# Cached rotary keys rotated on GpSimd before their transposition, and half of the page loads begun by SyncE

**Trace summary.** How to read it: one execution, slowest core, us unless ns; L and a number is a source line. 1 busy time by engine, 2 the same in 40 slices (tenths; PEclk the granted TensorE clock), 3 DMA queues, 4 the chain that set the end, 5 groups by cost and what they waited for, 6 DMA issues and landing times.

```text
span 1257.2 us, 23960 instructions
## 1 busy us (share of the span) xinstructions
PE 1208.9 (96%) x9212; PEld 1086.8 (86%) x9212; DVE 800.7 (64%) x1347; ACT 511.8 (41%) x925; POOL 198.2 (16%) x342
## 2 busy tenths in 40 slices
PE   6999999979999899999999999999899999999998
PEld 6987867769997799999999777777699969999998
DVE  6677675765774776654556857756667567766442
ACT  5232433253352455643432324233444334665331
POOL 2252422410000000000012723334000000000000
PEclk9999999989999999999999999999899999999999
DMA  9635764743579545554574556558346793545552
GB/s 369 223 84 159 232 185 146 233 170 134 180 295 371 204 179 180 173 196 169 191 257 180 158 166 196 164 167 285 114 160 235 302 393 113 199 169 190 178 181 89
DMA packets 76913, 250.40 MB, mean 199 GB/s; under 512 B 11473, under 2 KB 46625, under 8 KB 56449
## 3 DMA queue, kind: packets, MB, share of 16 engines
q1 hardware_dynamic: 61408, 197.22, 44.4%
q0 software_dynamic: 13424, 45.47, 11.1%
q10 hardware_dynamic: 1968, 6.18, 1.2%
HBM read 241.60 MB, written 7.46 MB: 198 GB/s over the span
## 4 chain that ended last, share of the span: by engine, by line
PE 79%; DVE 7%; DMA 5%; issue 4%; ACT 3%; PEld 1%; POOL 0%; POOLq 0%; SPq 0%; DVEq 0%; ACTq 0%; PEldq 0%
PE ps L1491 50%; PE ps L1500 19%; DMA ring<-in_units 3%; DMA big<-in_pages 2%; PE ps L1771 2%; DVE ring_r L786 1%; PE ps L1934 1%; PEld ps L1491 1%; DVE ssn L1128 1%; PE ps L1730 1%; PE ps L1731 1%; ACT big_r L466 1%; DVE rB L809 1%; DVE xg_r L802 1%; ACT qkA L466 1%
## 5 line engine op out<-in xcount | busy, mean ns | idle before, releaser
L1491 PE MATMUL ps<-qkA_r,ring_r 128*128 128x264 f32 x880 | 251.2, 285 | 0.0
L1500 PE MATMUL ps<-wuq_b,latT 128*128 128x260 f32 x1024 | 249.3, 394 | 1.1 <-ACT sc L466 0.9
L1500 PEld LDWEIGHTS ps<-wuq_b,latT 128*128 128x128 f32 x1024 | 192.7, 194 | 46.6 <-issue 14.6
L387 POOL DMA_DIRECT2D big<-in_pages x256 | 138.4, 541 | 213.2 <-DVEq L750 182.7
L1491 PEld LDWEIGHTS ps<-qkA_r,ring_r 128*128 128x128 f32 x880 | 167.2, 190 | 0.0
L1491 PE MATMUL ps<-big_r,ring_r 128*128 128x264 f32 x512 | 145.5, 284 | 0.0
L786 DVE TENSOR_TENSOR ring_r<-ring,latT_r 128x2048 fp32r<-128x2048 f32 x41 | 94.0, 2292 | 55.0 <-ACT latT_r L466 54.2
L466 ACT ACTIVATE latT_r<-ring 128x2048 fp32r<-128x2048 f32 (+1 forms) x43 | 80.7, 1876 | 105.0 <-DMA ring<-in_units 105.0
L466 ACT ACTIVATE qkA<-ps 128x512 f32<-128x512 f32 x86 | 51.0, 593 | 150.6 <-PE ps L1500 139.9
L1491 PE MATMUL ps<-xg_r,latT_r 128*128 128x264 f32 (+1 forms) x384 | 109.8, 286 | 0.0
L1128 DVE TENSOR_REDUCE ssn<-qkA 128x8 f32<-128x512 f32 x86 | 59.0, 686 | 70.2 <-ACT qkA L466 65.6
(11 more groups left out here) (378 smaller groups left out, 2881.7 us busy)
## 6 DMA issues: line engine op xcount, KB each, us to landing
ring<-in_units SPq DMA_DIRECT2D x135, 1024.0 KB, 4.9
big<-in_pages POOLq DMA_DIRECT2D x256, 144.0 KB, 3.4
latT<-in_pages SPq DMA_DIRECT2D x256, 128.0 KB, 2.7
big<-in_units SPq DMA_DIRECT2D x12, 1024.0 KB, 9.7
mat<-in_mats POOLq DMA_DIRECT2D x2, 2048.0 KB, 12.0
mat<-in_units SPq DMA_DIRECT2D x4, 1024.0 KB, 8.7
xg<-in_memt SPq DMA_DIRECT2D x2, 1024.0 KB, 5.6
out_mk<-latT ACTq DMA_DIRECT2D x2, 1024.0 KB, 3.9
```

The source lines that it names most:

```text
L387: pool.dma_start(lat[:, s, pg, :], pages[bass.ds(at_page[pg] * DEPTH + l, 1), :, 256:544] .rearrange("a p n -> p (a n)")).then_inc(lat_in[ ...
L1491: ins = mm(out, a(i, k), b(j, k), start=first and k + n == 0, stop=last and k == KD - 1 and n == 2)
L1500: ins = mm(out, a, b, start=i == 0, stop=i == len(pairs) - 1)
```

**Old kernel.**

| what | value |
|---|---|
| time, median of 3 | 1258.04 us (1253.97 to 1260.27) |
| span of the profiled execution | 1257.2 us |
| TensorE matmul, weight load busy | 96%, 86% |
| VectorE, ScalarE, GpSimd busy | 64%, 41%, 16% |
| share of the chain that ended last | TensorE 79%, VectorE 7%, DMA 5%, issue 4%, ScalarE 3% |

**Task.**

```python
def _rope(x, pos):
    half = x.shape[-1] // 2
    inv = ROPE_THETA ** (-jnp.arange(half, dtype=jnp.float32) / half)
    ang = pos.astype(jnp.float32)[:, None] * inv[None, :]
    cos = jnp.cos(ang)[:, None, :]
    sin = jnp.sin(ang)[:, None, :]
    x1, x2 = xf[..., :half], xf[..., half:]
    return jnp.concatenate([x1 * cos - x2 * sin, x2 * cos + x1 * sin], axis=-1)

# in _mla
    k_nope = jnp.einsum('bsc,chd->bshd', latent, w_uk)
    v = jnp.einsum('bsc,chd->bshd', latent, w_uv)
    k = jnp.concatenate([k_nope, jnp.broadcast_to(krope[:, :, None, :], (B, S, MLA_HEADS, QK_ROPE))], axis=-1)
    k = _rmsnorm(k, g_qk_k)
    k = jnp.concatenate([k[..., :QK_NOPE], _rope(k[..., QK_NOPE:], pos_k)], axis=-1)
    o = _causal_attend(q, k, v, pos_new, pos_k, QK_HEAD ** -0.5)
```

**Patch.** GpSimd rotates the rows of a sequence while tokens are on partitions (four operations of 16 x 32 or 16 x 16 elements a partition), into `krN`; TensorE transposes the result at step 6, after the values at step 5; VectorE copies it to `krC`. `rotary` multiplies `krC` alone. The tables are scaled by the gain on GpSimd, transposed on TensorE and written back over their place in `con` once in each layer, and loaded anew in the second. GpSimd begins pages 0 to 7 of sequences 1 to 7 and SyncE pages 8 to 15. ScalarE no longer copies the rows and squares them at step 5. VectorE no longer makes the second half of the queries.

```diff
@@ SyncE
+                at["lat_used"].free()
                 for b in range(B):
...
                         sp.dma_start(latT[:, pg, :], src[:, 0:256]).then_inc(lt_in[pg // 4], 16)
+                        if b and pg in (13, 15):
+                            if pg == 13:
+                                sp.wait_ge(sems["lat_used"], at["lat_used"].free())
+                            for pn in range(8, 12) if pg == 13 else range(12, PAGES):
+                                sp.dma_start(lat[:, b % 2, pn, :], pages[bass.ds(at_page[pn] * DEPTH + l, 1), :, 256:544]
+                                             .rearrange("a p n -> p (a n)")).then_inc(lat2_in[b % 2], 16)
@@ GpSimd
                 at_page = page_numbers(mybir.EngineType.Pool, 0)
+                if l:
+                    pool.dma_start(con[:, C_COS4:C_COS4 + 1024], consts[:, C_COS4:C_COS4 + 1024]).then_inc(con_in, 16)
+                wait_ge(con_in, 16 * (l + 1))
+                wait_ge(once_in, 16)
+                for table4 in (cos_old, sin_old):
+                    step(pool.tensor_scalar(table4, table4, gall[:, l, G_KR4:G_KR4 + 1], None, ALU.mult))
+                pool.sem_inc(sems["turn_in"], 1)
                 wait_ge(sems["lat_used"], at["lat_used"].free())
...
+                def rotate(b):
+
+                    wait_ge(lat_in[b % 2], natural_by_pool(l, b))
+                    if b:
+                        wait_ge(lat2_in[b % 2], natural_by_sp(l, b))
+                    else:
+                        wait_ge(sems["turn_ready"], l + 1)
+                    rows = lat[:, b % 2, :, 256:288]
+                    step(pool.tensor_tensor(krN[:, :, :], rows, cos_old, ALU.mult))
+                    step(pool.tensor_tensor(krS[:, :, :], rows, sin_old, ALU.mult))
+                    step(pool.tensor_tensor(krN[:, :, 0:16], krN[:, :, 0:16], krS[:, :, 16:32], ALU.subtract))
+                    step(pool.tensor_tensor(krN[:, :, 16:32], krN[:, :, 16:32], krS[:, :, 0:16], ALU.add))
+                    pool.sem_inc(sems["kr_turned"], 1)
+
+                rotate(0)
...
                 for b in range(1, B):
                     at_page = page_numbers(mybir.EngineType.Pool, b * PAGES)
                     wait_ge(sems["lat_used"], at["lat_used"].free())
-                    load(at_page, b % 2, range(PAGES))
+                    load(at_page, b % 2, range(PAGES // 2))
                     maximum()
+                    rotate(b)
                 maximum()
@@ ScalarE
-                        if pair == 3:
-                            if b == 0:
-                                act.wait_ge(gvs_out, 16 * (l + 1))
-                            act.wait_ge(lat_in[b % 2], 16 * PAGES * (l * (B // 2) + b // 2 + 1))
-                            f(krN[:, :, :], lat[:, b % 2, :, 256:288], ACT.Copy)
+                        if pair == 5:
+                            act.wait_ge(lat_in[b % 2], natural_by_pool(l, b))
+                            if b:
+                                act.wait_ge(lat2_in[b % 2], natural_by_sp(l, b))
                             f(krQ[:, :, :], lat[:, b % 2, :, 256:288], ACT.Square).then_inc(sems["kr_sq"], 1)
@@ VectorE
-                    step(v.tensor_copy(qbs[:, b % 2, :], qblk[:, b, :, :, :].rearrange("p s j h -> p (s j h)")))
+                    step(v.tensor_copy(qbs[:, b % 2, :], qblk[:, b, :, :].rearrange("p j h -> p (j h)")))
...
+                for table4 in (cos_old, sin_old):
+                    freed(v.tensor_copy(table4, tile().rearrange("p (g c) -> p g c", g=PAGES)))
+                tell("turn_ready")
...
                         elif n == 5:
-                            t = tile().rearrange("p (g n) -> p g n", g=4)
-                            cos4, sin4 = (con[:, c:c + 512].rearrange("p (g n) -> p g n", g=4) for c in (C_COS4, C_SIN4))
-                            step(v.scalar_tensor_tensor(krC[:, :, :], t, gain[:, G_KR4:G_KR4 + 1], cos4, ALU.mult, ALU.mult))
-                            freed(v.scalar_tensor_tensor(krS[:, :, :], t, gain[:, G_KR4:G_KR4 + 1], sin4, ALU.mult, ALU.mult))
-                            tell("kr_rot")
                             if b:
                                 values(before)
...
                         elif n == 6:
+                            freed(v.tensor_copy(krC[:, :, :], tile().rearrange("p (g n) -> p g n", g=4)))
+                            tell("kr_rot")
@@ TensorE
+                wait("turn_in")
+                for c0 in (C_COS4, C_SIN4):
+                    t = bank()
+                    pe.sem_inc(passed["pe"], 1)
+                    for g in range(4):
+                        ins = nc.tensor.transpose(t[:, P * g:P * g + P], con[:, c0 + P * g:c0 + P * g + P], ident)
+                    ready(ins)
...
                     for g in range(4):
-                        ins = product(t[:, 16 * g:16 * g + 16], [(krC[:, g, :], qbs[:, b % 2, 0:16]), (krS[:, g, :], qbs[:, b % 2, 16:32])])
+                        ins = mm(t[:, 16 * g:16 * g + 16], krC[:, g, :], qbs[:, b % 2, :], start=True, stop=True)
...
-                        if n == 5:
-                            wait("kr_sq")
+                        if n == 6:
+                            wait("kr_turned")
                             t = bank()
                             pe.sem_inc(passed["pe"], 1)
                             for g in range(4):
                                 ins = nc.tensor.transpose(t[:, P * g:P * g + P], krN[:, 4 * g:4 * g + 4, :], ident)
                             ready(ins)
+                        if n == 5:
                             if b:
                                 values(b - 1)
```

More of the change, by code:

```diff
@@ L95 @@
     gate_in=0, gate_la=0, gate_dec=0, qbd_ready=0, att_ready=0, gvs_ready=0, gst_ready=0, gla_state=0, gla_raw=0, mix_side=0,
-    kr_rot=0, dec_max=0, dec_in=0, dec_sum=0, olat_ready=0, km_raw=0, km_stat=0, km_ready=0,
+    turn_ready=0, kr_rot=0, dec_max=0, dec_in=0, dec_sum=0, olat_ready=0, km_raw=0, km_stat=0, km_ready=0,
     xq_raw=0, xq_stat=0, xk_ready=0, xv_sum=0, head_out=0, x_in=0, x_p=0, x_t=0, hot_q=0, xs_in=0, hot_p=0, xs_out=0, xo_ready=0,
     ff_in=0, ff_done=0,
-    pooled_ready=0, dec_amax=0, km_sum=0, xq_sum=0,
+    pooled_ready=0, dec_amax=0, km_sum=0, xq_sum=0, turn_in=0, kr_turned=0,
 )
@@ L111, in part_of, with natural_by_pool, natural_by_sp @@
     return PARTS.get(b * 8 + n - lag)
-POOL_STEPS = 20
+POOL_STEPS = 22 + 4 * B
+def natural_by_pool(l, b):
+    first, half = 16 * PAGES, 8 * PAGES
+    layer = first + half * (B // 2 - 1) if b % 2 == 0 else half * (B // 2)
+    return l * layer + (first if b % 2 == 0 else half) + half * (b // 2)
+def natural_by_sp(l, b):
+    uses = B // 2 - 1 if b % 2 == 0 else B // 2
+    return 8 * PAGES * (l * uses + (b // 2 if b % 2 == 0 else b // 2 + 1))
 def decoder(nc, units, xt, memt, pages, table, gains, mats, consts, gstate, pstate, pstate_nat,
@@ L156, in decoder @@
         qt = sb("qt", [P, 2, B, H])
-        qblk = sb("qblk", [P, B, 2, 4, H])
+        qblk = sb("qblk", [P, B, 4, H])
         snew = sb("snew", [P, B, H])
@@ L172, in decoder @@
         qg = sb("qg", [NOPE, H, B])
-        qbs = sb("qbs", [P, 2, 32])
+        qbs = sb("qbs", [P, 2, 16])
         sprod = sb("sprod", [QK, H, B])
@@ L217, in decoder @@
         psq = [qkA_f[:, 0:512], qkA_f[:, 512:1024], qkB_f[:, 1536:2048]]
-        krS, krC = within(qkB_f, 0, 4, PG), within(qkB_f, 512, 4, PG)
+        krS, krC = within(qkB_f, 0, PAGES, ROPE), within(qkB_f, 512, 4, PG)
+        cos_old, sin_old = (within(con, c, PAGES, ROPE) for c in (C_COS4, C_SIN4))
         wa, wb = within(mix_f, 0, 2, 400), within(mix_f, 4 * T, 2, 400)
@@ L228, in decoder @@
         s_raw, s_sq, s_norm, s_cos, s_rot = (within(m, c, 2, H * B)[0:QK] for c in (720, 784, 848, 912, 976))
-        q_sin, q_swap = s_raw[:, 0, :], s_raw[:, 1, :]
         xS, xP = within(qkA_f, 0, 4, 2, NM), within(sq_f, 0, 4, 2, NM)
@@ L278, in decoder @@
         lat_in = [sem(f"lat_in{s}") for s in range(2)]
+        lat2_in = [sem(f"lat2_in{s}") for s in range(2)]
         half_in, x_in = sem("half_in"), [sem(f"x_in{a}") for a in range(2)]
@@ L628, in keys @@
                             split_units(1, hi_mk)
-                        if pair == 3:
-                            if b == 0:
-                                act.wait_ge(gvs_out, 16 * (l + 1))
-                            act.wait_ge(lat_in[b % 2], 16 * PAGES * (l * (B // 2) + b // 2 + 1))
-                            f(krN[:, :, :], lat[:, b % 2, :, 256:288], ACT.Copy)
+                        if pair == 5:
+                            act.wait_ge(lat_in[b % 2], natural_by_pool(l, b))
+                            if b:
+                                act.wait_ge(lat2_in[b % 2], natural_by_sp(l, b))
+                                act.sem_inc(passed["act"], 1)
                             f(krQ[:, :, :], lat[:, b % 2, :, 256:288], ACT.Square).then_inc(sems["kr_sq"], 1)
@@ L934, in _ @@
```

(13 more changed lines are left out.)

**Outcome.** New time over old: 1.114, so slower.

The changed kernel took 1400.24 us (1396.16 to 1413.86), the kernel before 1257.72 us in the same comparison: a ratio of 1.114, 95% interval 1.1099 to 1.1181. It is 143 us slower.

The account below looks back on a forecast made before the run. TensorE was taken to bound the kernel; 5.5 us idle, 2.2 us clock and about 7 us rotary product, less 1.2 us for tables, made 13.5 us a layer, 27 us in all: 1231 us, 8 in 10 between 1214 and 1246.

Parts of the forecast that it names:

- GpSimd's four operations would be covered: GpSimd's rotation after the maximum: at most 1.31 us each, about 5 us a sequence, hidden behind some four steps of about 2 us.
- The way to the other side: GpSimd's rotation doubles to over 10 us, misses step 6 by some 3 us in sixteen sequences: about 1279 us; slower given 0.05.
- The gains: Both layers: less idle time, a faster TensorE clock and a halved rotary product, less table transposes; 27 us together.
- The wait for the transposes: TensorE's gaps before late sequences' rotary-row transposes, 1.70 and 5.19 us; 5.5 of 6.9 us idle a layer gained.
- the rotary product: On TensorE, halved from 1.85 to about 0.93 us: 0.9 us in each of eight sequences, about 7 us.
- the values of the late sequence: TensorE after the longer gap: values 3.64 us against 1.93 from a lowered clock; with the transposes 2.2 us given back.
- taken the second layer as the first: The gain of 13.5 us a layer was assumed equal in both layers, giving 27 us.
- The tables' transposes: Eight table transposes on TensorE cost two groups of about 0.6 us, 1.2 us a layer.
- memory work would take a part: ScalarE's and VectorE's memory work in the last sequence leaves 5.5 of 6.9 us idle time a layer as gained.

**Why the prediction was wrong.**

I had forecast 1231 us, 27 us faster; the kernel takes 1400 us.

- **The main cause.** At a change between element-wise operations (additions, products) and the reduction over partitions GpSimd shows nothing, in most places for 5.6 to 7.7 us, in a few for up to 10.1. The change put a rotation (element-wise) behind nearly every maximum (a reduction), so two such switches stand in nearly every sequence: the program has 33 of the instructions that stand at one, against 5 before. Both stand on the chain from a sequence's maxima to the transposes of the next one's rotated rows: 5.70 + 6.93 of its 18.7 us. With the reduction replaced by a copy, and the rest of the change in place, the kernel took 1238.9 us; with nothing but a four-element addition after each reduction the kernel before, 1258.8 us in that comparison, rose to 1329.7 us. The Trainium skill bears on it: the GPSIMD Engine Reference, section 2.1 Instruction dispatch, says that the first call to freshly loaded code on GpSimd also pays a load of about 6 us, with no instruction in the profile to show for it. The trace agrees with the size in most places (5.6 to 7.7 us) and with the want of a visible instruction. The program's own name for what stands there, `PseudoReloadLibraryIndex`, fits a load of code; that the time goes into one no run here shows.

- **The step that failed** was that GpSimd's four operations would be covered: I put them at about 5 us a sequence after the maximum, against some four steps of TensorE of about 2 us. Both were sized rightly: the operations took 4.1 us, 4.6 us with the gaps between them, and where the transposes waited for nothing, 8.7 us lay between maxima and transposes. What stood ahead of the reduction and between it and the rotation, 12.6 us, was not in the sum. It could be read in the kernel before: the reduction that followed on additions began 6.2 us after its operand was ready, the next one 0.28 us after. I took the 11 us of "issue" ahead of that first reduction as a wait of no interest, since it occurred once in a layer.

- **What the 12.6 us do** (5.70 and 6.93). The maxima come at step 1 and the transposes at step 6, five steps of some 2 us of products and what stands between them; 18.7 us is more than that. So TensorE waits for the rotation in 14 of the 16 sequences, 76.1 us or 5.4 each, and 44.1 us ahead of the values, 24.7 of them for the exponentials, which also wait for the late maximum, and most of the rest for VectorE, whose work stands behind the same maximum (86.9 us of its idle time end with it). Between the profiled executions of the changed kernel and of the one with the copy lie 163.7 us (1401.8 less 1238.1). Of these 46.0 are longer busy time of TensorE (1246.6 less 1200.6, the same 9096 instructions), and 117.7 are left for idle time, against 120.2 in the two waits. The busy time grew as the granted clock fell. It is granted at one of two levels, 1.2 and 2.4 GHz: from 100 to 375 us, while the first layer's sequences ran, the mean was 0.86 of the higher one, against 0.96 with the copy (73.70 to 270.40 us). From 311 to 321 us, for instance, during one of the longest switches, TensorE was busy for 3.8 of 10 us, and from 321 to 330 us the granted clock was 0.50.

- **The way to the other side** that I named, the rotation missing its step because the operations take twice as long, had the right end and the wrong road: they didn't slow down, and the time was not 1279 us but 121 us more, as the two switches take nearly three times as long as the rotation (12.6 against 4.6 us).

- **The gains** exist without the switches, and somewhat smaller: 27 us forecast, 18 measured between the kernel before and the changed one when both copy the maximum in place of the reduction (1257.0 and 1238.9). The wait for the transposes went wholly, from 15.8 us in the kernel before to none; the rotary product fell from 1.85 to 0.96 us (0.93 forecast); the values of the late sequence took 1.94 us where they had taken 3.64 at a granted clock of 0.50 (265.3 to 270 us of the kernel before). What is missing lies mostly outside the sequences. For the sequences I had forecast 14.7 us a layer, without the tables, and taken the second layer as the first. From the first key product to the first memory product the first layer shrank by 10.3 us (206.95, from 70.65 to 277.60, to 196.70, from 73.70 to 270.40) and the second by 16.4 us (203.85, from 691.47 to 895.32, to 187.46, from 687.24 to 874.70): together 26.6 of 29.4 us. The tables' transposes held the next product back by 1.7 and 1.4 us, where I had put 1.2. The profiled executions lie 19.1 us apart (1257.2 less 1238.1), so another 4.5 us were lost elsewhere; no run says to what, and executions of the kernel with the copy differ by up to 12 us. The first layer gained less: TensorE still waits in its last sequence for VectorE and ScalarE, which have the memory's squares and splits to do. TensorE's timeline of the kernel with the copy, in the last sequence of the first layer:

```profile
255.81 1.99 PE L1541 MATMUL ps<-wuq_b,latT 128*128 128x260 f32 x8 [0.88 <-ACT sc L511]
257.74 1.94 PE L1817 MATMUL ps<-big,pr 128*32 128x256 f32 x32
261.64 0.70 PE L1865 MATMUL ps<-area,ones 128*128 128x256 f32 x2 [1.97 <-DVEq L795]
262.18 0.50 PE L1867 MATMUL ps<-ones,area 128*128 128x1 f32 x4
262.54 3.42 PE L1541 MATMUL ps<-wuq_b,latT 128*128 128x260 f32 x8
```

  Two waits, 0.88 and 1.97 us, are left, and a step that took 1.99 us takes 3.42 after them. I had said that memory work would take a part, and put it at 1.4 us a layer. The wait of 1.97 us stands in the first layer alone.

- **What stays open.** With the rotation on VectorE the kernel took 1257.3 us, so it wins nothing over the kernel before; of the 18 us to the kernel with the copy the traces name 12 as waits for VectorE. A kernel that keeps the rotation on GpSimd and finds the maximum over the partitions on another engine was not tried.

**What to carry to other kernels.**

Before you give an engine new work, look at what it did just before and just after, not only at how long the work takes: on GpSimd a reduction over partitions next to additions cost mostly 5.6 to 7.7 us at each change, more than the operations themselves (0.39 us for the reduction, 4.6 us for the rotation). Idle time marked "issue" ahead of one instruction is worth a question even if it occurs once in a layer: compare the same instruction where it follows on another kind, and the difference is the price of putting the two side by side. Keep operations of one kind together on that engine, or give one kind to another engine; a copy may stand beside either additions or products without a gap.

**What was not expected of the hardware.**

The switch goes both ways. From the reduction to the next addition or product it took 6.7 to 7.7 us. Ahead of the reduction, where it was seen to begin with the operand's arrival, it took 5.6 to 5.9 us on the chain of the changed kernel in ten sequences, but 6.8 to 10.1 us in the last two of each layer. The longest of the first layer:

```profile
310.11 0.29 DVE mxp L1194
310.90 10.07 issue
320.97 0.39 POOL mx L482
```

During the two of 10.1 us the 16 DMA engines were 0.80 busy, at 328 and 329 GB/s, and during the ten of 5.6 to 5.9 us 0.27 to 0.59. That the traffic lengthens a switch was not tested.

A copy of 128 x 4 elements between products needed none, and 0.06 us after it a product began.

The switches leave no mark in the DMA queues that the profile calls instruction queues: 74 and 39 packets before, 73 and 40 after, with 33 switches in place of 5.

```profile
q8 instruction: 73, 1.20, 0.3%
q14 instruction: 40, 0.33, 0.1%
```

The price of a switch depends on where it stands. In the kernel before, 28 more of them cost 71 us, 2.5 us each, since part of that time GpSimd had to spare. In the changed kernel 32 more than with the copy cost 161 us, 5.0 us each (1400.2 less 1238.9), as both of a sequence stand on one chain.

A page loaded by SyncE went in more packets: its queue moved 16128 packets more than before for 112 pages (77536 less 61408), 144 each, while GpSimd's queue had 13424 packets in all for 256 pages and its other loads. No cost of it was seen: SyncE's pages landed 2.6 us after their issue, GpSimd's 2.9 us.
